# One decoder layer on eight cores: VectorE rounds the first weight piece, two chunks are multiplied by halves, and the residual is transposed in one place

### Which function is being tuned?

```python
h = x
h = h + _hybrid_mixer(_rmsnorm(h, mix_norm_g[l]), w_in[l], ...)            # begins with xn @ w_in
h = h + _memory_cross_attention(_rmsnorm(h, mem_q_norm_g[l]), mem, ...)
h = h + _swiglu(_rmsnorm(h, ffn_norm_g[l]), w_gate[l], w_up[l], w_down[l])
return _rmsnorm(h, final_norm_g)

def _memory_cross_attention(xn, mem, mem_g, w_mq, w_mkv, w_mo):
    q = (xn @ w_mq).reshape(b, s, H_MEM, MEM_HD)
    kv = (_rmsnorm(mem, mem_g) @ w_mkv).reshape(b, m, H_MEM, 2 * MEM_HD)
    ...
```

### What was edited?

In the head VectorE instead of ScalarE rounds the first ckvf piece (with a semaphore of its own, first_w_hi), and the counts that wait for ScalarE's roundings go down by one. The function that multiplies the first ckvf chunk in three passes over the four token tiles (x_hi with w_hi, x_lo with w_hi, x_hi with w_lo), each pass waiting only for what it reads, now also does the second chunk. In the middle both transposes of the residual stand behind the last piece of mk, wom1 and mq each run in one stretch, the first piece of mv goes ahead of mq, and the square of the residual is taken by ScalarE at the step that adds wom1. As SyncE loads in the order of use, the slab with the first two pieces of mv is now loaded ahead of those of mq.

```diff
@@ -102,9 +102,8 @@
 STEPS += gemm("wof") + take("wof") + [("PT", MLA, 2), ("PT", MLA, 3), ("mem row",)] + gemm("mk", 0, 1)
 STEPS += attend(MLA, 0) + attend(MLA, 1) + attend(MLA, 2) + attend(MLA, 3) + [("PV out", MLA)] + gemm("mk", 1, 4)
 STEPS += [("mixT", MLA), ("ssq", MLA)] + gemm("mk", 4, 6)
-STEPS += gemm("mk", 6, 7) + gemm("wom0") + take("wom0") + gemm("wom1", 0, 3) + [("hT", 0, 0)] + gemm("wom1", 3) + take("wom1")
-STEPS += gemm("mk", 7) + take("mk") + gemm("mq", 0, 4) + [("hT", 0, 1)] + gemm("mv", 0, 1) + [("h sum", 0)] + gemm("mq", 4)
-STEPS += gemm("mv", 1, 2) + take("mq")
+STEPS += gemm("mk", 6, 7) + gemm("wom0") + take("wom0") + gemm("wom1") + take("wom1") + gemm("mk", 7)
+STEPS += [("hT", 0, 0), ("hT", 0, 1)] + take("mk") + gemm("mv", 0, 1) + [("h sum", 0)] + gemm("mq") + gemm("mv", 1, 2) + take("mq")
 STEPS += gemm("mv", 2, 3) + [("mqT",)] + gemm("mv", 3, 4) + [("MS",)] + gemm("mv", 4, 7) + [("MPT",)] + gemm("mv", 7) + take("mv")
 STEPS += [("MPV",)] + gemm("mo0") + take("mo0") + gemm("mo1", 0, 3) + [("hT", 1, 0)] + gemm("mo1", 3) + take("mo1")
 STEPS += gemm("gate0", 0, 3) + [("hT", 1, 1)] + gemm("gate0", 3, 4)
@@ -496,7 +495,7 @@
         bank_full = [sem(f"bank_full{i}") for i in range(8)]
         bank_read = {e: [sem(f"bank_read_{e}{i}") for i in range(8)] for e in ("ACT", "DVE")}
         w_loaded = {i: sem(f"w_loaded{i}") for i in sorted({SLOT_OF[n] for n in range(NS) if SLABS[n][0] not in PARTED})}
-        w_hi, w_lo, w_used = sem("w_hi"), sem("w_lo"), sem("w_used")
+        first_w_hi, w_hi, w_lo, w_used = sem("first_w_hi"), sem("w_hi"), sem("w_lo"), sem("w_used")
         part_loaded = {(name, i): sem(f"loaded_{name}_{i}") for name in PARTED for i in range(KD) if (name, i) != ("ckvf", 0)}
         head_loaded = sem("head_loaded")
         x_loaded = [head_loaded] + [sem(f"x_loaded{i}") for i in range(1, KD)]
@@ -774,6 +773,8 @@
 
             def split_piece(n):
                 name, i = PIECES[n]
+                if (name, i) == ("ckvf", 0):
+                    return
                 act.wait_ge(*piece_loaded(n))
                 if HELD_BEFORE[n] is not None:
                     act.wait_ge(*released[HELD_BEFORE[n]])
@@ -862,6 +863,9 @@
                                        scale=st(H_RSTD + 1)).then_inc(read((name,), "ACT"), 1)
                         if j == LAST_GROUP:
                             act.activation(junk[:, 0:1], ones[:, :], ACT.Sqrt)
+                    elif name == "wom1":
+                        act.wait_ge(*taken(("wom1",), "DVE"))
+                        act.activation(junk[:, :], resid[:, :], ACT.Square, scale=1.0 / 32, accum_out=st(H_MS)).then_inc(h_squared, 1)
                     elif name == "down0":
                         act.wait_ge(*taken(("down0",), "DVE"))
                         act.activation(junk[:, 0:256], resid[:, 0:256], ACT.Square, scale=1.0 / 32,
@@ -955,10 +959,10 @@
                 elif kind == "h sum":
                     i = step[1]
                     act.wait_ge(*taken((ADDED[i] + "1",), "DVE"))
-                    if i < LAST:
+                    if 0 < i < LAST:
                         act.activation(junk[:, :], resid[:, :], ACT.Square, scale=1.0 / 32,
                                        accum_out=st(H_MS + i)).then_inc(h_squared, 1)
-                    else:
+                    elif i == LAST:
                         act.activation(junk[:, 256:], resid[:, 256:], ACT.Square, scale=1.0 / 32,
                                        accum_out=st(H_MS + i + 1)).then_inc(h_squared, 1)
                         src = full(step)
@@ -1011,7 +1015,10 @@
                 name, i = PIECES[n]
                 g = GAIN_AT[GAIN_OF[name]] + i
                 hi, lo = halves(n)
-                dve.wait_ge(w_hi, SPLIT_COUNT[n])
+                if (name, i) == ("ckvf", 0):
+                    dve.wait_ge(first_w_hi, 1)
+                else:
+                    dve.wait_ge(w_hi, SPLIT_COUNT[n] - 1)
                 dve.scalar_tensor_tensor(lo, raw(n), gains[:, g:g + 1], hi.bitcast(F32), ALU.mult,
                                          ALU.subtract).then_inc(w_lo, 1)
 
@@ -1045,6 +1052,10 @@
                 kind = step[0]
                 if kind == "x":
                     k = step[1]
+                    if k == 0:
+                        dve.wait_ge(head_loaded, 16)
+                        g, n = GAIN_AT["mix"], NUMBER[("ckvf", 0)]
+                        dve.tensor_scalar(halves(n)[0], raw(n), gains[:, g:g + 1], None, ALU.mult).then_inc(first_w_hi, 1)
                     dve.wait_ge(x_hi, k + 1)
                     dve.tensor_tensor(xt[:, k, 1, :], x_of(k), xt[:, k, 0, :].bitcast(F32),
                                       ALU.subtract).then_inc(x_lo, 1)
@@ -1379,19 +1390,26 @@
                 if not last:
                     mm.then_inc(w_used, 1)
 
-            def first_chunk():
-                hi, lo = halves(NUMBER[("ckvf", 0)])
-                dst = [claim(("ckvf", t))[:, 0:CKVF] for t in range(NT)]
-                pe.wait_ge(x_hi, 1)
-                pe.wait_ge(w_hi, 1)
+            def chunk_by_halves(k):
+                n = NUMBER[("ckvf", k)]
+                hi, lo = halves(n)
+                if k == 0:
+                    dst = [claim(("ckvf", t))[:, 0:CKVF] for t in range(NT)]
+                else:
+                    dst = [bank[use[("ckvf", t)][0]][:, 0:CKVF] for t in range(NT)]
+                pe.wait_ge(x_hi, k + 1)
+                if k == 0:
+                    pe.wait_ge(first_w_hi, 1)
+                else:
+                    pe.wait_ge(w_hi, SPLIT_COUNT[n] - 1)
                 for t in range(NT):
-                    pe.matmul(dst[t], xt[:, 0, 0, t * P:(t + 1) * P], hi, start=True, stop=False, skip_group_check=True)
-                pe.wait_ge(x_lo, 1)
+                    pe.matmul(dst[t], xt[:, k, 0, t * P:(t + 1) * P], hi, start=k == 0, stop=False, skip_group_check=True)
+                pe.wait_ge(x_lo, k + 1)
                 for t in range(NT):
-                    pe.matmul(dst[t], xt[:, 0, 1, t * P:(t + 1) * P], hi, start=False, stop=False, skip_group_check=True)
-                pe.wait_ge(w_lo, 1)
+                    pe.matmul(dst[t], xt[:, k, 1, t * P:(t + 1) * P], hi, start=False, stop=False, skip_group_check=True)
+                pe.wait_ge(w_lo, SPLIT_COUNT[n])
                 for t in range(NT):
-                    mm = pe.matmul(dst[t], xt[:, 0, 0, t * P:(t + 1) * P], lo, start=False, stop=False, skip_group_check=True)
+                    mm = pe.matmul(dst[t], xt[:, k, 0, t * P:(t + 1) * P], lo, start=False, stop=False, skip_group_check=True)
                 mm.then_inc(w_used, 1)
 
             for step in STEPS:
@@ -1400,8 +1418,8 @@
                     pe.wait_ge(zeros_made, 1)
                     for _ in range(10):
                         pe.matmul(bank[7][:, :], zeros_bf[:, 0:P], zeros_bf[:, :], start=True, stop=True, skip_group_check=True)
-                elif step == ("gemm", "ckvf", 0):
-                    first_chunk()
+                elif step in (("gemm", "ckvf", 0), ("gemm", "ckvf", 1)):
+                    chunk_by_halves(step[2])
                 elif kind == "gemm":
                     name, i = step[1:]
                     if name == "ckvf":
```

### What did one profiled run look like?

One profiled execution on the slowest core, in us unless ns is written; L12 is line 12 of the kernel. 1 busy time (PEld: TensorE's weight loads), 2 busy tenths in 40 slices (PEclk: granted clock), 3 DMA queues, 4 the chain that ended last, 5 costly groups with the idle time before them and its releaser, 6 DMA issues.

```text
span 215.9 us, 4331 instructions; the slowest of 8 cores (214.2 to 215.9 us)
## 1 busy us (share of the span) xinstructions
PE 207.0 (96%) x1349; PEld 140.7 (65%) x1349; DVE 89.0 (41%) x166; ACT 79.4 (37%) x161; POOL 38.3 (18%) x61
## 2 busy tenths in 40 slices
PE   6899999999999999999999999999999999999991
PEld 2789988865886788867588677775333334456770
DVE  2799836836773825366436393312101001010101
ACT  3888336236665554416444252220030010400002
POOL 7489823500050500010102001000000000000000
PEclk9999999999999999999999999999999999999997
DMA  5999999999999999753999999999999999999801
GB/s 152 242 313 287 312 309 321 321 326 356 326 344 338 342 305 299 229 203 99 318 307 332 260 360 335 336 337 339 295 334 323 336 333 341 345 322 319 304 7 49
DMA packets 20501, 62.90 MB, mean 291 GB/s; under 512 B 2304, under 2 KB 4608, under 8 KB 20480
## 3 DMA queue, kind: packets, MB, share of 16 engines
q1 hardware_dynamic: 20160, 61.98, 88.2%
q0 software_dynamic: 176, 0.52, 1.0%
q10 hardware_dynamic: 144, 0.13, 0.2%
HBM read 62.36 MB, written 0.26 MB: 290 GB/s over the span
## 4 chain that ended last, share of the span: by engine, by line
PE 90%; ACT 2%; DVE 2%; issue 2%; DMA 2%; ACTq 0%; DVEq 0%
PE bank L1307 36%; PE bank L1299 12%; PE bank L1301 12%; PE bank L1300 12%; PE bank L1314 5%; PE bank L1366 4%; PE bank L1552 2%; PE bank L1523 2%; PE bank L1368 2%; DMA head<-in_head 2%; DVE w_halves L1015 1%; PE bank L1610 1%; PE bank L1518 1%; PE bank L1497 1%; PE bank L1321 1%
## 5 line engine op out<-in xcount | busy, mean ns | idle before, releaser
L1015 DVE SCALAR_TENSOR_TENSOR w_halves<-w_raw,head,w_halves 128x512 fp32r<-128x512 f32 (+2 forms) x37 | 27.1, 757 | 21.8 <-ACT w_halves L781 21.6
L781 ACT ACTIVATE w_halves<-w_raw,head 128x512 fp32r<-128x512 f32 (+2 forms) x37 | 22.7, 635 | 16.8 <-DMA w_raw<-in_w 5.9
L1299 PE MATMUL bank<-w_halves,xt 128*128 128x512 f32 (+1 forms) x60 | 21.2, 354 | 0.4 <-DVE w_halves L1015 0.4
L662 POOL TENSOR_TENSOR stat<-stat,neg_half 128x1 f32<-128x1 f32 (+3 forms) x8 | 6.1, 766 | 83.8 <-DVE stat L1263 37.5
L1300 PE MATMUL bank<-w_halves,xt 128*128 128x512 f32 (+1 forms) x60 | 20.8, 347 | 0.0
L1301 PE MATMUL bank<-w_halves,xt 128*128 128x512 f32 (+1 forms) x60 | 20.8, 347 | 0.0
L1138 DVE SCALAR_TENSOR_TENSOR hidden<-bank,stat,silu 128x512 f32<-128x512 f32 (+1 forms) x3 | 2.1, 706 | 33.7 <-PE bank L1307 33.7
L1307 PE MATMUL bank<-w_raw,h_t 128*64 128x512 f32 (+1 forms) x64 | 14.2, 574 | 0.0
L1299 PEld LDWEIGHTS bank<-w_halves,xt 128*128 128x128 f32 x60 | 11.3, 189 | 2.7 <-issue 1.4
L1299 PE MATMUL bank<-xt,w_halves 128*128 128x512 f32 x32 | 12.8, 399 | 0.0
L1301 PE MATMUL bank<-xt,w_halves 128*128 128x512 f32 x32 | 12.6, 394 | 0.0
(11 more groups left out here) (291 smaller groups left out, 394.0 us busy)
## 6 DMA issues: line engine op xcount, KB each, us to landing
w_raw<-in_w SPq DMA_DIRECT2D x49, 512.0 KB, 17.2
late_x<-in_w SPq DMA_DIRECT2D x19, 512.0 KB, 11.6
w_raw<-in_w SPq DMA_DIRECT2D x10, 384.0 KB, 14.0
late_km<-in_w SPq DMA_DIRECT2D x4, 512.0 KB, 11.5
late_vm<-in_w SPq DMA_DIRECT2D x4, 512.0 KB, 14.4
x_raw<-in_xt SPq DMA_DIRECT2D x7, 256.0 KB, 7.5
first_x_raw<-in_w SPq DMA_DIRECT2D x3, 512.0 KB, 18.7
late_mem<-in_w SPq DMA_DIRECT2D x3, 512.0 KB, 12.7
```

Source lines behind the costliest of these rows:

```text
L662: return pool.tensor_tensor(dst, src, neg_half[:, 0:src.shape[1]], ALU.pow)
L781: act.activation(halves(n)[0], raw(n), ACT.Copy, scale=gains[:, g:g + 1]).then_inc(w_hi, 1)
L1015: dve.scalar_tensor_tensor(lo, raw(n), gains[:, g:g + 1], hi.bitcast(F32), ALU.mult, ALU.subtract).then_inc(w_lo, 1)
L1299: pe.matmul(dst, lhs[0], rhs[0], start=first, stop=False, skip_group_check=True)
```

### How long did it take before?

| | |
|---|---|
| time, median of 3 runs | 218.05 (217.28 to 218.44) |
| the profiled execution's own time | 217.47 |
| its span (slowest core; all cores 214.2 to 215.9) | 215.9 |
| TensorE matmuls (PE) busy | 207.0 (96%) |
| VectorE (DVE) busy | 89.0 (41%) |
| ScalarE (ACT) busy | 79.4 (37%) |
| GpSimd (POOL) busy | 38.3 (18%) |
| moved from HBM, mean rate over the span | 62.36 MB, 290 GB/s |
| granted TensorE clock of the core, 1.0 being full speed | 0.993 |
| TensorE on the chain that ended last | 90% of the span |

### Did it help?

New time over old: 0.9975, so close to no change.

The changed kernel takes 217.03 us, where the kernel before takes 217.57 in the same series (medians of 22 runs each); the ratio is 0.9975, with a 95% interval of 0.9963 to 0.9987, that is 0.54 us less (0.28 to 0.81). The profiled execution of the changed kernel took 217.40 us with a span of 215.8, on its slowest core. The forecast of 217.5 us started from 218.05, the median of 3 runs of the kernel before; over 22 runs that kernel takes 217.57, so it is the saving, and not the absolute time, that can be compared with the forecast.

The account below looks back on a forecast made before the run. TensorE, busy for 96% of the span, was taken to bound the kernel. From 218.05 us, 0.2 for the head and 0.3 for the middle were subtracted, giving about 217.5 us, range 216.6 to 218.4.

Parts of the forecast that it names:

- 0.2 of it in the head: Head: chunk and keys piece end about 1 us sooner, mostly turned into a wait at the third chunk; 0.2 us counted.
- 0.3 in the middle: Middle: savings of 0.13 + 0.15 and about as much again at most, less up to 0.3 us of wait; 0.3 us counted.
- the broken run of wom1: Middle: breaking wom1 makes its last four matmuls cost 0.58 instead of 0.45 us; one stretch saves 0.13.
- the second pair of transposes: Middle: costs 0.37 us by itself, should cost near 0.22 put behind the first pair; saves 0.15.
- one switch into mq instead of two: Middle, into mq: saves at most about as much again as 0.13 + 0.15 us.
- a wait for h_t: Middle, before mq: VectorE's remainder and two multiplications must fit beside one mv piece; up to 0.3 us may come back.
- the slower side: Middle: squaring first delays VectorE, mq waits over 1 us for h_t, moved slab shifts loads; 219.3 us, slower 0.10.
- a second one without a wait: Head: the second chunk, taken by halves, follows the first at once, where it waited 0.41 us for VectorE.
- TensorE wait ahead of the third chunk: Head: ScalarE, waiting until 7.90 for the first keys piece's DMA, holds the third chunk; the saved microsecond becomes a wait.
- The first start: Head: with VectorE rounding the first weights, the first chunk can start about 0.5 us earlier than 6.12.
- The risk of the loads: Middle: mv's slab loaded ahead of mq's shifts the loads; part of the slower case of 219.3 us, chance 0.10.

### Why was the prediction right, and where steps of it missed?

The forecast was 217.5 us from 218.05, a saving of 0.5 us, 0.2 of it in the head and 0.3 in the middle. Measured was a ratio of 0.9975, 0.54 us. The main cause of the gain is twofold. In the middle every core's TensorE needs 0.26 us less for the stretch from the first matmul of wom0 to the transposes of the memory queries. In the head the third chunk starts earlier on those cores on which the first data land late, and with the head alone changed the slowest core's span was 0.5 us shorter (standard error 0.2), the average core's 0.20 shorter, the fastest core's the same. The sum of the forecast came out. Its division was less good, as far as the runs can tell: the head gave the slowest core more than 0.2 us and the middle less than 0.3, and that the two nearly cancelled was luck.

**The middle: the mechanism was right, two of its terms were not.** The forecast took away 0.13 us for the broken run of wom1, 0.15 for the second pair of transposes, up to as much again (0.28) for one switch into mq instead of two, and gave back up to 0.3 for a wait for h_t. On the chain wom went from 3.75 to 3.60, near the 0.13. The transposes went from 0.74 to 0.44, twice what was forecast. mq went from 3.76 to 3.66 (3.60 where it doesn't wait for h_t), so the switch was worth 0.10 to 0.16, little more than half of its bound at most. That the transposes would cost so little could be read in the kernel before, whose chain has four of them in one run:

```profile
141.43 0.44 PE bank L1314 x4
```

Together it is 0.55 us less, and the stretch went from 14.21 to 13.95, so about 0.3 came back, as forecast. It came back ahead of mq, where the two one-column matmuls grew from 0.12 to 0.35. With a second piece of mv put in front of mq, and the same number of switches, they took 0.12 again and the stretch was 13.63: the wait for h_t costs 0.32 us. Why it is there can be read from ScalarE and VectorE in the timeline of core 2 of the changed kernel:

```profile
124.52 0.63 ACT L868 ACTIVATE junk<-resid 128x512 f32<-128x512 f32 x1 [4.89 <-DVE resid L1040]
...
125.15 0.71 ACT L782 ACTIVATE w_halves<-late_x,head 128x512 fp32r<-128x512 f32 x1
...
125.96 0.75 DVE L1022 SCALAR_TENSOR_TENSOR w_halves<-late_x,head,w_halves 128x512 fp32r<-128x512 f32 x1 [1.53 <-ACT w_halves L782]
...
126.63 0.75 DVE L1266 TENSOR_TENSOR h_t<-bank,head 128x256 f32<-128x256 f32 x2
...
127.30 0.35 PE L1590 MATMUL bank<-stat,same_row 128*128 128x1 f32 x2
127.63 1.08 PE L1318 MATMUL bank<-late_x,h_t 128*64 128x256 f32 x8
```

ScalarE squares the residual first and rounds an mv piece after it, VectorE stands idle for 1.53 us until it may make that piece's remainder, and only then come the two multiplications into h_t. They end at 127.38, and mq starts at 127.63. This was the mechanism given for the slower side, with over 1 us of wait; it exists, but at 0.3 us.

**Not foreseen: a gap behind the middle.** In the gate product, 10 us behind the start of the memory values' product, eight matmuls in a row take 2.02 us from their start to the next instruction on 6 of the 8 cores of the changed kernel, and 1.87 on the others; in the kernel before it is 1 core of 8. Over the executions with the old middle it is 1 of 16 cores, and over those with the changed middle 19 of 24; but with 8 matmuls of the head left out as well it is none of 8, so it hangs on more than the middle. Timeline of TensorE on core 2, the kernel before and the changed one:

```profile
153.13 1.94 PE L1307 MATMUL bank<-late_ckv,h_t 128*64 128x512 f32 x8
155.00 0.38 PE L1572 MATMUL bank<-stat,same_row 128*128 128x1 f32 x2
...
153.18 2.08 PE L1318 MATMUL bank<-late_ckv,h_t 128*64 128x512 f32 x8
155.19 0.38 PE L1590 MATMUL bank<-stat,same_row 128*128 128x1 f32 x2
```

With smaller differences elsewhere, the part from the memory values' product to TensorE's last wait is 0.10 us longer on the average core of the changed kernel (68.28, before 68.18), so of the 0.26 about 0.16 is left at the end. What opens the gap stays open; the profile names no wait for it.

**The head: right in its mechanism, sized from one core.** The forecast said that a first chunk earlier by about 0.5 us and a second one without a wait would make TensorE wait ahead of the third chunk, held by ScalarE's wait for the DMA of the first keys piece, and that 0.2 us would be left. Three things show the mechanism. In three executions with the changed head 16 of 24 cores wait for VectorE right ahead of the third chunk; with the old head 2 of 16 did. With 8 matmuls of the first two chunks left out, 1.1 us of work, the third chunk started at 11.65 instead of 11.71 and the kernel's ratio to the one before was 0.9973, as good as unchanged. With the keys piece's columns taken from data that were already there, the third chunk started at 11.33. The keys piece isn't the only load in this chain: of the 24 cores ScalarE waits for it on 13, on 7 others for the piece just ahead of it (the second ckvf piece), and on 4 for neither.

What was missed is which cores gain. ScalarE takes up the first keys piece between 7.1 and 8.6 us on every core of the two kernels and of the kernels with one part alone, whether the core's first data came early or late. By the time at which ScalarE starts on the first data (early under 5.1 us, late from 5.1), the third chunk starts, on the average core, at

| | old head (16 cores) | changed head (24 cores) |
|---|---|---|
| early | 11.61 (10 cores) | 11.66 (13 cores) |
| late | 12.15 (6 cores) | 11.78 (11 cores) |

On a late core of the old head TensorE waited for ScalarE ahead of the first chunk and 0.4 us for VectorE ahead of the second, but not ahead of the third, which came 6.55 to 6.59 us after the first rounding on all 6 cores. So what the changed head saved there reached the third chunk: it gains 0.4 us (0.5 without one core of the changed head that starts at 13.41, told of below). On 7 of the 10 early cores TensorE waited 0.3 to 0.8 us for VectorE ahead of the second chunk; with the changed head this wait stands ahead of the third instead, and nothing is gained. The traced core on which the 0.2 us rested was an early one (4.92). The time is that of the slowest core, so with the head alone changed the average core's 0.20 us understates it: the ratio of the times was 0.9979 (0.9956 to 1.0002) and the slowest core's span 0.51 us shorter. With the middle alone the ratio was 0.9999 (0.9971 to 1.0027). So 0.2 us for the head was nearer to the average core than to the metric, and 0.3 for the middle was more than the 0.16 us that is left of it at the end; the times alone are too wide to divide the 0.54 us.

**The first start: the term was too large.** It was to come about 0.5 us earlier, the length of ScalarE's rounding. On the cores that wait for it, it came 0.88 us after ScalarE begins on the first data, where it was 1.20: 0.3 us, as TensorE then waits for the rounding of x (0.63 us long) instead. In the profiled executions of the two kernels, the cores with ScalarE's first rounding before 4.45 start the first chunk at 5.59 or 5.60 in both, with that rounding at 4.21 as at 4.44: the ten warm-up matmuls stand ahead of it there, and nothing is gained. On the 16 of 24 cores that wait ahead of the third chunk anyway, the missing 0.2 us would only have made that wait longer.

**The risk of the loads: no wait for a weight was seen.** The slab with the first mv pieces loaded ahead of mq's gave TensorE no wait for a weight in this stretch, and from the queries' transposes to the memory values' product it takes 9.23 us, before 9.24. Whether the moved loads have to do with the gap in the gate product was not tried. The chain after names a DMA for 9% of the span, but that is a load in another place. Timeline of TensorE on core 2 of the changed kernel, its slowest with core 4:

```profile
52.85 0.41 PE L1325 MATMUL bank<-ident,qf_nat 128*128 128x128 f32 x2 [0.34 <-ACT qf_nat L825]
53.43 0.93 PE L1515 MATMUL bank<-upto,logf_r 128*128 128x512 f32 x3 [0.17 <-issue]
```

and of the kernel before, on its own slowest core:

```profile
52.91 0.41 PE L1314 MATMUL bank<-ident,qf_nat 128*128 128x128 f32 x2 [0.33 <-ACT qf_nat L824]
```

Both cores lost 0.8 to 1.0 us here: from the third chunk to the first matmul of wom0 they take 108.55 and 108.54, where most cores take 107.5 to 107.7. On the one of the changed kernel a 512 KB load landed at 48.1 after 20.5 us, ScalarE's and VectorE's work on the queries slid back by it, and TensorE stood still; what ScalarE was late for on the one of the kernel before, these rows don't say. Such a loss can also swallow what the head has saved: in the run with the keys piece taken from the first data, the core with the earliest third chunk (10.71) lost as much here (108.56) and had, at 215.3, one of the two longest spans.

### What carries over to other kernels?

Before counting a saving on the engine that bounds a kernel, find the next instruction on it that some other chain releases, and follow that chain back to a load or to an engine that works without a pause: whatever is saved ahead of that instruction beyond its slack becomes a wait. Do this on several cores, early and late ones, because the metric is the slowest. Where small transposes and sums are gathered to spare TensorE its switches, ask how long the engines that read them have until their result is needed; here one more piece of independent work ahead of mq gave back the 0.32 us that gathering them cost in this stretch, though one run cannot show it in the time. And look in the profile that is already there for a run of the same length before a cost is estimated: four transposes in one run stood in the kernel before, at 0.44 us.

### What did the runs show of the hardware that was not expected?

VectorE's remainder of the third x chunk, a subtraction of two SBUF operands, took 1.36 us while GpSimd added two tensors of the same size, and 0.69 us without that. Timeline of core 4 of the changed kernel:

```profile
7.07 0.69 DVE L1060 TENSOR_TENSOR xt<-x_raw,xt 128x512 fp32r<-128x512 f32 x1 [0.97 <-ACT xt L801]
...
9.63 1.29 POOL L710 TENSOR_TENSOR acc<-sq 128x512 f32<-128x512 f32 x1 [2.75 <-ACT sq L808]
10.11 1.36 DVE L1060 TENSOR_TENSOR xt<-x_raw,xt 128x512 fp32r<-128x512 f32 x1 [0.56 <-ACT xt L801]
```

VectorE's instruction ends at 11.47, 0.55 us after GpSimd's at 10.92. This is no chance of one core: in the seven profiled executions, 56 cores, VectorE's remainder of the third chunk starts 0.47 to 1.36 us behind GpSimd's addition, and on 54 cores it ends 0.54 to 0.56 us after that addition, whenever it had started; on the other two it starts only as the addition ends. The later it starts, the shorter it looks: 1.36 us long when it starts 0.48 behind, 0.81 when it starts 1.03 behind. By itself it takes 0.69. This lies in the chain that holds the third chunk. The Trainium skill, page "SBUF — State Buffer", section "SBUF: two separate sides", says that the port pair which VectorE and GpSimd share is an exclusive lock for the whole instruction, taken by whichever starts first, also between a VectorE operation with two SBUF inputs and a GpSimd operation that reads SBUF; by that rule VectorE would begin when GpSimd ends, and the rows agree. What VectorE still needs then, 0.55 us, is 0.14 less than the 0.69, for which the rows show no reason. A kernel without GpSimd's addition there wasn't tried.

With the head alone changed, one core whose first data landed at 6.3 us ran its first matmuls at about half pace. Timeline of that core, four matmuls of 296 columns to a line:

```profile
7.19 1.33 PE L1404 MATMUL bank<-w_halves,xt 128*128 128x296 f32 x4 [1.04 <-ACT xt L802]
8.32 1.19 PE L1407 MATMUL bank<-w_halves,xt 128*128 128x296 f32 x4
9.30 1.19 PE L1410 MATMUL bank<-w_halves,xt 128*128 128x296 f32 x4
...
10.94 0.70 PE L1407 MATMUL bank<-w_halves,xt 128*128 128x296 f32 x4
```

The second and third line start 0.98 us apart, 0.245 for a matmul; from 10.94 on such lines start 0.54 apart, 0.135 for a matmul. TensorE had stood idle for 1.04 us before. The third chunk began at 13.41 and the core's span was 216.7, 1.0 above the next one; that execution took 218.29 us, where the median was 217.55. The granted clock reads 1.00 in this stretch all the same, so these rows don't show that it was the clock. Nor was the idle time enough: in the run with the keys piece taken from the first data, a core that had stood idle for 1.80 us before its first chunk, at 7.13, started its next lines 0.78, 0.63 and 0.54 us apart. The cause stays open.
